# Two pieces of keys in every step, own norm by a 0/1 matrix, and the work ahead of the first product reordered

## The chip, the cores and the metric

The kernel runs on the 8 cores of one Trainium2 chip, the same program on each with its own data. The metric is device time in microseconds of the slowest core. Nothing is sent between the cores; all of them read their weights from the chip's memory (HBM).

## What is computed

One decoder layer on 512 tokens of width 2048, in float32. Of the reference, what matters here:

```python
c_act = jax.nn.silu(c)
mod = c_act @ w_ada[l] + b_ada[l]                  # 2048 x 6144
shift, scale, gate = jnp.split(mod, 3, axis=-1)
h = _rms_norm(x, pre_norm[l]) * (1.0 + scale[:, None]) + shift[:, None]
proj = h @ w_in[l]                                 # split into conv, forgetting and sparse attention parts
...
y = jnp.concatenate([y_a * jax.nn.silu(z_a), y_f * jax.nn.silu(z_f),
                     y_n * jax.nn.silu(z_n)], axis=-1) @ w_out[l]
x = x + gate[:, None] * _rms_norm(y, post_norm[l])
```

Keys and values are needed of all 512 tokens on every core; queries, gates and the output only of the core's own 64 tokens (66 with the halo of the convolution).

## The kernel before

**Stream.** All weights lie in one long array in the order of use, in units of at most 1024 columns (512 KB). SyncE alone issues their loads, in order, into 12 slots of `w_raw`: the load of unit u waits until unit u - 12 has been used (`ada_used` from VectorE or `unit_used` from TensorE). `load_order` (L159) writes the order.

**Steps.** The first stage is a loop of 16 steps k, one for each 128 rows of `w_in`. A step's stream has four "ada" units of 512 KB (two halves of scale and of shift for these 128 columns of h), the unit "first" (448 KB: 7 tiles of 128 columns of keys and values), and in some steps an "early" unit. `ada_unit` (L1159) multiplies a unit by the broadcast activation of c (`c_bc`) and sums it, on VectorE. After the fourth one, ScalarE makes `h_hi[k]` (L986), the rounded half of h, and h in full (L990); VectorE subtracts to get `h_lo[k]` (`h_low`, L1205). Each weight is split likewise: `hi_half` on ScalarE (L933), `lo_half` on VectorE (L1120). A product is three matmuls of 512 columns: hi x hi, hi x lo, lo x hi. `first(k)` (L631) adds 3 x 7 matmuls into banks 0 to 6, which stay open over all 16 steps.

**Early pieces.** Six more key tiles (`kw` 1 and `kf` 0 to 4) are made in the same stage. Only bank 7 is left for them, so each is summed in pieces: `EARLY` (L122) lists (step, tile, first k, last k), one piece of 4 to 8 k-tiles in each step from 3 on. `early(e)` (L648) waits on `early_out` until the piece before has left the bank; `early_sum` (L1178) copies or adds it to SBUF on VectorE. VectorE works in a fixed order: in step k, ada unit 0, `h_low(k-1)`, ada unit 1, low half of the early unit of k-1, ada unit 2, the sum of step k-2's piece, ada unit 3, low half of first(k). Five pieces (15 k-tiles) are left for a tail behind step 15, in banks 6, 5, 4, 7, 6, woven in the stream with four ada units of the gate.

**Own norm.** The core's own 66 tokens are loaded once more as columns (`xo_T`), issued behind the stream's unit 14. ScalarE squares them in step 2 (L939), TensorE sums over partitions with a matrix of ones (`own_sums`, 16 products), ScalarE takes the root in step 3 (L974), VectorE the reciprocal and the multiply of `xo_T` in step 5 (L1218, L1219).

**Start.** c is activated, spread to a diagonal `c_diag` on VectorE (L1134) and broadcast over the partitions by four matmuls with ones (L605); VectorE copies the result to `c_bc` (L1151). Four blocks of x are squared (L941), scaled (L1147), transposed on TensorE (L621) and copied to `xT` by VectorE (first block) and ScalarE.

**Behind the tail** come the units of three panels (values), the compression, own panels, attention and the output product, paced by the same 12 slots. The change touches none of them.

## Time and profile before

| | us |
|---|---|
| median of three timed runs | 507.0 |
| lowest, highest | 506.7, 557.45 |
| the profiled execution | 506.41 |
| its span on the slowest core (core 2) | 504.6 |
| spans of the eight cores | 495.6 to 504.6 |

Busy time, as a share of the span: TensorE 92%, its weight loads 62%, VectorE 58%, ScalarE 32%. The core reads 150.4 MB of HBM, 299 GB/s over the span. The highest of the three runs is one in which one half of the chip was disturbed. Rows of the trace are of core 2, times from the start of its span. A matmul's duration overlaps with the next one's: what counts is the distance from start to start. "Share" of the DMA engines can pass 1.00 in a short window by a few hundredths.

### The profile page before, as it was taken

The numbers are of one execution on the slowest core, as the hardware profiler recorded it, in microseconds if no ns is written. First come the engines' busy times: TensorE is split into PE (matmuls) and PEld (weight loads), VectorE is DVE, ScalarE is ACT, GpSimd is POOL, SyncE is SP. The second block draws the span as 40 slices with busy tenths as digits, with TensorE's granted clock in tenths as the row PEclk, the third lists the DMA queues.
The fourth block names the chain that finished last, engine by engine and source line by source line (L and its number), as shares of the span: only waits on it lengthen the run. The fifth ranks groups of instructions, "written<-read, shape, count | busy, mean of one in ns | idle before, by whom it ended". The sixth has DMA issues, their size and how long they took to land.

```text
span 504.6 us, 6080 instructions; the slowest of 8 cores (495.6 to 504.6 us)
## 1 busy us (share of the span) xinstructions
PE 465.3 (92%) x2296; PEld 310.8 (62%) x2296; DVE 294.1 (58%) x528; ACT 162.4 (32%) x269; POOL 1.4 (0%) x5
## 2 busy tenths in 40 slices
PE   1868979999999899899999999999999999999995
PEld 0556858788887776466555666666555575765341
DVE  2899887987998765113323388985747544231112
ACT  4663235454344421013121325553212321132212
POOL 0000000000000000000000000000000000000000
PEclk9988999999999999989999999999999999999998
DMA  7999997999999868999999999999999999997992
GB/s 217 326 330 327 320 331 243 319 315 296 317 323 322 280 199 189 295 341 337 301 342 337 300 270 330 324 323 337 308 325 328 322 313 319 334 327 221 205 399 104
DMA packets 47176, 151.34 MB, mean 300 GB/s; under 512 B 5493, under 2 KB 6533, under 8 KB 46636
## 3 DMA queue, kind: packets, MB, share of 16 engines
q1 hardware_dynamic: 46924, 150.68, 93.0%
q8 instruction: 18, 0.29, 0.3%
q10 hardware_dynamic: 192, 0.27, 0.1%
q14 instruction: 10, 0.08, 0.1%
q0 software_dynamic: 32, 0.01, 0.0%
HBM read 150.39 MB, written 0.55 MB: 299 GB/s over the span
## 4 chain that ended last, share of the span: by engine, by line
PE 69%; DMA 14%; DVE 10%; issue 3%; ACT 2%; SPq 1%; DVEq 0%
DMA w_raw<-stream 13%; PE bank L594 12%; PE bank L729 11%; PE bank L596 11%; PE bank L595 11%; PE bank L750 6%; DVE w_raw L1174 4%; DVE w_lo L1120 3%; PE bank L639 3%; PE bank L642 3%; PE bank L645 3%; PE bank L740 2%; DMA rel<-rel_bias 2%; PE bank L605 1%; PE bank L869 1%
## 5 line engine op out<-in xcount | busy, mean ns | idle before, releaser
L933 ACT ACTIVATE w_hi<-w_raw 128x512 fp32r<-128x512 f32 (+6 forms) x92 | 73.3, 797 | 207.2 <-DMA w_raw<-stream 188.9
L1120 DVE TENSOR_TENSOR w_lo<-w_raw,w_hi 128x512 fp32r<-128x512 f32 (+6 forms) x92 | 82.2, 899 | 80.8 <-ACT w_hi L933 80.3
L594 PE MATMUL bank<-w_hi,h_hi 128*128 128x512 f32 (+1 forms) x192 | 73.2, 381 | 3.5 <-DVE w_lo L1120 3.5
L596 PE MATMUL bank<-w_hi,h_lo 128*128 128x512 f32 (+1 forms) x192 | 68.8, 358 | 0.0
L595 PE MATMUL bank<-w_lo,h_hi 128*128 128x512 f32 (+1 forms) x192 | 68.7, 358 | 0.0
L729 PE MATMUL bank<-w_raw,xo_mix 128*64 128x512 f32 (+2 forms) x288 | 66.0, 561 | 0.0
L594 PEld LDWEIGHTS bank<-w_hi,h_hi 128*128 128x128 f32 x192 | 36.4, 189 | 29.7 <-issue 20.0
L594 PE MATMUL bank<-h_hi,w_hi 128*128 128x512 f32 x112 | 45.4, 405 | 5.0 <-DVE kw L1187 1.9
L596 PE MATMUL bank<-h_hi,w_lo 128*128 128x512 f32 x112 | 44.3, 396 | 0.0
L595 PE MATMUL bank<-h_lo,w_hi 128*128 128x512 f32 x112 | 44.2, 394 | 0.0
L596 PEld LDWEIGHTS bank<-w_hi,h_lo 128*128 128x128 f32 x192 | 36.4, 190 | 5.7
L595 PEld LDWEIGHTS bank<-w_lo,h_hi 128*128 128x128 f32 x192 | 36.5, 190 | 4.5 <-issue 0.2
L639 PE MATMUL bank<-h_hi,w_hi 128*128 128x512 f32 x112 | 30.8, 417 | 5.8 <-ACT h_hi L986 5.7
L750 PE MATMUL bank<-w_raw,zs 128*64 128x512 f32 x128 | 30.8, 602 | 0.0
L729 PEld LDWEIGHTS bank<-w_raw,xo_mix 128*64 128x64 f32 x288 | 17.1, 136 | 21.4 <-issue 17.6
L594 PEld LDWEIGHTS bank<-h_hi,w_hi 128*128 128x128 f32 x112 | 21.4, 191 | 14.0 <-issue 3.7
L1174 DVE CUSTOM_DVE_ANT_0 w_raw<-w_raw,c_bc,b 128x1024 f32<-128x1024 f32 x16 | 21.5, 1344 | 13.8 <-DMA w_raw<-stream 13.8
L645 PE MATMUL bank<-h_lo,w_hi 128*128 128x512 f32 x112 | 28.1, 390 | 1.5 <-DVE h_lo L1208 1.5
L642 PE MATMUL bank<-h_hi,w_lo 128*128 128x512 f32 x112 | 29.1, 400 | 0.0
L639 PEld LDWEIGHTS bank<-h_hi,w_hi 128*128 128x128 f32 x112 | 21.8, 198 | 11.7 <-issue 4.1
L1174 DVE CUSTOM_DVE_ANT_0 w_raw<-w_raw,c_bc,b_gate 128x1024 f32<-128x1024 f32 x16 | 21.4, 1339 | 8.2 <-DMA w_raw<-stream 8.2
L642 PEld LDWEIGHTS bank<-h_hi,w_lo 128*128 128x128 f32 x112 | 22.1, 197 | 5.0
(202 smaller groups left out, 550.8 us busy)
## 6 DMA issues: line engine op xcount, KB each, us to landing
w_raw<-stream SPq DMA_DIRECT2D x224, 512.0 KB, 9.5
w_raw<-stream SPq DMA_DIRECT2D x34, 256.0 KB, 9.5
w_raw<-stream SPq DMA_DIRECT2D x18, 448.0 KB, 9.2
x_sb<-x SPq DMA_DIRECT2D x4, 1024.0 KB, 11.9
w_raw<-stream SPq DMA_DIRECT2D x7, 384.0 KB, 6.0
w_raw<-stream SPq DMA_DIRECT2D x8, 274.0 KB, 7.5
w_raw<-stream SPq DMA_DIRECT2D x8, 262.0 KB, 8.4
bias_t<-t_rows SPq DMA_DIRECT2D x6, 128.0 KB, 4.8
```

The costliest lines, as they stand in the source:

```text
L594: pe.matmul(dst, a_hi, b_hi, start=first, stop=False)
L595: pe.matmul(dst, a_hi, b_lo, start=False, stop=False)
L596: return pe.matmul(dst, a_lo, b_hi, start=False, stop=last)
L639: pe.matmul(bank[m][:, :], hi[:, cs[m]], h_hi[:, k, :], start=k == 0, stop=False)
L642: pe.matmul(bank[m][:, :], lo[:, cs[m]], h_hi[:, k, :], start=False, stop=False)
L645: mm = pe.matmul(bank[m][:, :], hi[:, cs[m]], h_lo[:, k, :], start=False, stop=k == KT - 1)
L729: mm = pe.matmul(dst[rows, 0:n], xo_mix[:, k, 0:OWN], raw(w)[:, ws], start=k < 2, stop=k >= KT - 2)
L740: mm = pe.matmul(bank[6 - a][rows, w1 * CMP_HID:(w1 + 1) * CMP_HID], tokens, raw(w)[:, cs], start=r < 2, stop=r >= CMP_STRIDE - 2)
L750: mm = pe.matmul(bank[half][n * OWN:(n + 1) * OWN, :], zs[:, m, :], raw(w)[:, n * S:(n + 1) * S], start=i == 0, stop=i == KT - 1)
L933: act.activation(split(w)[0], raw(w), ACT.Copy).then_inc(hi_done, 1)
L1120: dve.tensor_tensor(lo, raw(w), hi.bitcast(F32), ALU.subtract).then_inc(lo_done, 1)
L1174: dve.tensor_tensor_reduce(src, src, c_bc[:, half * HALF:(half + 1) * HALF], scale, mid[:, i:i + 1] if half else bias, ALU.mult, ALU.add, ...
```

## The change

- Pieces: `plan_pieces` makes the list by a rule: one piece in step 1, two in every step from 2 on, of at most 4 k-tiles, the tiles in turn; step 16, the tail, takes what is left. The k-tiles of steps 1 to 15 are then 2, 5, 7, 7, 6, 6, ... 6 (before, from step 3: 4, 5, 6, 7, 8, 8, 6, 6, 6, 6, 6, 7, 6), and the tail has pieces of 3, 2, 2, 1, 1 (before 5, 4, 3, 2, 1).
- Both pieces of a step come in one load unit. The first of two (`FRONT`) is multiplied inside `first(k)`, behind its hi x hi products, and counts in a semaphore of its own; the second behind `first(k)`. Both use bank 7.
- VectorE's order in step k is ada unit 0, `h_low(k-1)`, ada unit 1, front sum of k-1, ada units 2 and 3, back sum of k-1, low half of the pieces of k, low half of first(k). ScalarE rounds all units of a step ahead of `h_hi`.
- The stream has the step's fourth ada unit behind its other units.
- Own norm: the sums of the squares are those of x's rows, which the start has anyway. A 0/1 matrix (`own_sel`, 512 x 66, on the chip as 128 x 264) picks the core's rows; scaled by `rstd` and multiplied by ones (4 products instead of 16) it gives 1/norm of each own token in all partitions.
- Start: the small loads go ahead of x; c is spread by 16 matmuls with the activated column as a broadcast weight and the identity as the moving side, ahead of the bias product; the copies of `c_bc` come ahead of x's scaling; one ada unit is taken ahead of the last block of x; ScalarE's copies of the second block go behind the last square.

```diff
-EARLY = [(3, 0, 0, 4), (4, 1, 0, 5), (5, 2, 0, 6), (6, 3, 0, 7), (7, 4, 0, 8), (8, 5, 0, 8),
-         (9, 0, 4, 10), (10, 1, 5, 11), (11, 2, 6, 12), (12, 3, 7, 13), (13, 4, 8, 14), (14, 5, 8, 15), (15, 0, 10, 16),
-         (KT, 1, 11, 16), (KT, 2, 12, 16), (KT, 3, 13, 16), (KT, 4, 14, 16), (KT, 5, 15, 16)]
+def plan_pieces():
+    made, pieces = [0] * len(EARLY_TILES), []
+    turn = itertools.cycle(range(len(EARLY_TILES)))
+    for step in range(1, KT):
+        if step >= 2:
+            t = next(turn)
+            pieces.append((step, t, made[t], min(step, made[t] + PIECE_MOST)))
+            made[t] = pieces[-1][3]
+        t = next(turn)
+        pieces.append((step, t, made[t], min(step + 1, made[t] + PIECE_MOST)))
+        made[t] = pieces[-1][3]
+    rest = sorted((made[t], t) for t in range(len(EARLY_TILES)) if made[t] < KT)
+    return pieces + [(KT, t, k0, KT) for k0, t in rest]
+PIECE_MOST = 4
+EARLY = plan_pieces()
...
+EARLY_UNITS = [[e for e in range(NE) if EARLY[e][0] == step] for step in range(1, KT)] + [[e] for e in range(NE - N_TAIL, NE)]
+UNIT_OF = {e: u for u, pieces in enumerate(EARLY_UNITS) for e in pieces}
+FRONT = [pieces[0] for pieces in EARLY_UNITS if len(pieces) == 2]
...
+        return [("early", (u,), sum(EARLY[e][3] - EARLY[e][2] for e in pieces) * P)
+                for u, pieces in enumerate(EARLY_UNITS) if EARLY[pieces[0]][0] == step]
...
-        units += [("ada", (n, half), HALF) for half in range(2) for n in (KT + k, k)]
-        units += [("first", (k,), FIRST_W)] + early(k)
+        ada = [("ada", (n, half), HALF) for half in range(2) for n in (KT + k, k)]
+        units += ada[:3] + [("first", (k,), FIRST_W)] + early(k) + ada[3:]
...
+LO_ORDER = [w for ws in STEP_W for w in ws[1:] + ws[:1]]
+LO_ORDER += SPLIT_W[len(LO_ORDER):]
...
-            load_x(0)
             sp.dma_start(cols[:, :], columns).then_inc(cols_in, 16)
             sp.dma_start(cst[:, :], consts).then_inc(const_in, 16)
+            load_x(0)
             sp.dma_start(hot[:, :], onehot).then_inc(misc_in, 16)
             sp.dma_start(rel[0:BUCKETS, :], rel_bias).then_inc(misc_in, 16)
             for s in range(1, ST):
                 load_x(s)
+            sp.dma_start(sel[:, :, :].rearrange("p s n -> p (s n)"), own_sel).then_inc(sel_in, 16)
...
+            pe.wait_ge(c_ready, 1)
+            for n in range(4):
+                for i in range(4):
+                    mm = pe.matmul(bank[n][:, i * P:(i + 1) * P], c_act[:, 4 * n + i:4 * n + i + 1].to_broadcast([P, P]), ident,
+                                   start=True, stop=True)
+                mm.then_inc(c_mm, 1)
...
-                pe.wait_ge(x_sq, ST + 1)
-                for k in range(KT):
-                    mm = pe.matmul(bank[7][:, 0:HALO], ones, xo_mix[:, k, :], start=k == 0, stop=k == KT - 1)
+                pe.wait_ge(own_picked, 1)
+                for s in range(ST):
+                    mm = pe.matmul(bank[7][:, 0:HALO], ones, sel[:, s, :], start=s == 0, stop=s == ST - 1)
...
+                for e in FRONT:
+                    if EARLY[e][0] == k:
+                        early(e)
                 pe.wait_ge(*lo_of(w))
...
+                if e in FRONT:
+                    mm.then_inc(front_mm, 1)
+                else:
+                    mm.then_inc(unit_used, 1)
...
+            own_sums()
             for k in range(KT):
                 first(k)
-                if k == OWN_SUM:
-                    own_sums()
                 for e in range(NE):
-                    if EARLY[e][0] == k:
+                    if EARLY[e][0] == k and e not in FRONT:
                         early(e)
...
-                if s == 2:
-                    turned_x(1)
+            turned_x(1)
             turned_x(2)
             turned_x(3)
...
-                act.activation(own_rstd[:, 0, :], bank[7][:, 0:HALO], ACT.Sqrt, scale=1.0 / D,
-                               bias=eps_c[:, :]).then_inc(x_std, 1)
+                act.activation(own_rstd[:, 0, :], bank[7][:, 0:HALO], ACT.Copy).then_inc(own_spread, 1)
...
-                hi_half(STEP_W[k][0])
+                for w in STEP_W[k]:
+                    hi_half(w)
...
-            fence(dve.tensor_tensor(c_act[:, :], cols[:, R_C:R_C + KT], c_tmp[:, :], ALU.mult))
-            dve.wait_ge(const_in, 16)
-            dve.tensor_tensor(c_diag[:, :, :], c_act[:, :].rearrange("p (k n) -> p k n", n=1).to_broadcast([P, KT, P]),
-                              ident.rearrange("p (k n) -> p k n", k=1).to_broadcast([P, KT, P]),
-                              ALU.mult).then_inc(diag_done, 1)
+            dve.tensor_tensor(c_act[:, :], cols[:, R_C:R_C + KT], c_tmp[:, :], ALU.mult).then_inc(c_ready, 1)
...
+            for s in range(ST):
+                if s == ST - 1:
+                    ada_unit(0)
+                dve.wait_ge(x_std, s + 1)
+                fence(dve.reciprocal(rstd[:, s:s + 1], rstd[:, s:s + 1]))
+                dve.tensor_scalar(x_sb[:, s, :], x_sb[:, s, :], rstd[:, s:s + 1], None, ALU.mult).then_inc(xn_done, 1)
+                if s == 0:
+                    for b in range(4):
+                        dve.wait_ge(xT_mm, b + 1)
+                        dve.tensor_copy(*xT_quarter(0, b)).then_inc(xT_dve, 1)
+            dve.wait_ge(sel_in, 16)
+            dve.tensor_tensor(sel[:, :, :], sel[:, :, :], rstd[:, :].rearrange("p (s n) -> p s n", n=1)
+                              .to_broadcast([P, ST, HALO]), ALU.mult).then_inc(own_picked, 1)
...
+            def front_sum(step):
+                for e in FRONT:
                     if EARLY[e][0] == step:
                         early_sum(e)
+            def back_sum(step):
+                for e in range(NE - N_TAIL):
+                    if EARLY[e][0] == step and e not in FRONT:
+                        early_sum(e)
+            def step_halves(step):
+                back_sum(step - 1)
+                for w in STEP_W[step][1:] + STEP_W[step][:1]:
+                    lo_half(w)
...
                 for q in range(ADA_PER):
-                    ada_unit(ADA_PER * k + q)
+                    if k + q > 0:
+                        ada_unit(ADA_PER * k + q)
                     if k == OWN_NORM and q == 0:
-                        dve.wait_ge(x_std, ST + 1)
-                        fence(dve.reciprocal(own_rstd[:, :, :], own_rstd[:, :, :]))
+                        dve.wait_ge(own_spread, 1)
+                        dve.wait_ge(x_in[ST], 16)
                         dve.tensor_tensor(xo_T[:, :, :], xo_T[:, :, :], own_rstd[:, :, :].to_broadcast([P, KT, HALO]),
                                           ALU.mult).then_inc(own_normed, 1)
                     if q == H_AT and k >= 1:
                         h_low(k - 1)
-                    if q == EARLY_LO_AT and k >= 1:
-                        for w in STEP_W[k - 1][1:]:
-                            lo_half(w)
-                    if q == FLUSH_AT and k >= 2:
-                        early_sums(k - 2)
-                lo_half(STEP_W[k][0])
+                    if q == FRONT_AT and k >= 1:
+                        front_sum(k - 1)
+                step_halves(k)
```

## Rows read from the trace of the kernel before

**Rows 1.** Page, part 1: busy us (share of the span) xinstructions by engine.

```profile
PE 465.3 (92%) x2296; PEld 310.8 (62%) x2296; DVE 294.1 (58%) x528; ACT 162.4 (32%) x269; POOL 1.4 (0%) x5
```

**Rows 2.** Busy by stage; last columns: granted clock, DMA share, GB/s.

```profile
36.00:72.00 36.00, 31.84 (x143) 25.13 (x141) 31.15 (x51) 12.00 (x16) 0.00 (x0) 0.94 1.00 324
72.00:84.00 12.00, 10.82 (x41) 8.77 (x42) 11.36 (x18) 5.77 (x8) 0.00 (x0) 0.86 0.74 240
84.00:168.00 84.00, 83.32 (x363) 67.43 (x361) 71.08 (x103) 36.84 (x63) 0.00 (x0) 1.00 0.99 317
168.00:200.00 32.00, 28.82 (x125) 22.27 (x127) 21.64 (x35) 10.31 (x18) 0.00 (x0) 1.00 0.70 210
200.00:245.00 45.00, 42.57 (x204) 25.38 (x201) 10.74 (x18) 6.72 (x10) 0.00 (x0) 0.96 1.00 316
```

**Rows 3.** TensorE's waits, 33 to 199 us: total us, times, longest us.

```profile
PE bank L639 <- ACT h_hi L986: 5.7, 2, 3.9
PE bank L594 <- DVE w_lo L1120: 2.1, 3, 0.8
PE bank L594 <- DVE kw L1187: 1.9, 1, 1.9
```

**Rows 4.** The chain, 186 to 216 us: start us, us, what.

```profile
195.77 0.47 PE bank L594
...
198.74 1.01 PE bank L729 x4
...
200.27 12.08 DMA w_raw<-stream
...
213.78 0.50 PE bank L594
```

**Rows 5.** ScalarE's timeline, rounding of first; in brackets idle time, releaser.

```profile
72.27 0.95 ACT L933 ACTIVATE w_hi<-w_raw 128x896 fp32r<-128x896 f32 x1 [6.55 <-DMA w_raw<-stream]
...
131.85 0.96 ACT L933 ACTIVATE w_hi<-w_raw 128x896 fp32r<-128x896 f32 x1 [6.72 <-DMA w_raw<-stream]
...
168.49 0.95 ACT L933 ACTIVATE w_hi<-w_raw 128x896 fp32r<-128x896 f32 x1 [5.61 <-DMA w_raw<-stream]
```

**Rows 6.** TensorE's timeline: own sums, and start of step 15.

```profile
53.10 3.68 PE L628 MATMUL bank<-xo_mix,cst 128*128 128x66 f32 x32
...
174.00 1.75 PE L639 MATMUL bank<-h_hi,w_hi 128*128 128x512 f32 x7
```

**Rows 7.** VectorE's timeline: step 5's multiply, and step 12.

```profile
67.45 1.26 DVE L1219 TENSOR_TENSOR xo_T<-xo_T,own_rstd 128x1056 f32<-128x1056 f32 x1
...
135.92 0.69 DVE L1208 TENSOR_TENSOR h_lo<-x_mix,h_hi 128x512 fp32r<-128x512 f32 x1
136.53 1.28 DVE L1174 CUSTOM_DVE_ANT_0 w_raw<-w_raw,c_bc,cols 128x1024 f32<-128x1024 f32 x1
...
137.73 0.96 DVE L1120 TENSOR_TENSOR w_lo<-w_raw,w_hi 128x768 fp32r<-128x768 f32 x1
138.60 1.35 DVE L1174 CUSTOM_DVE_ANT_0 w_raw<-w_raw,c_bc,half_sc 128x1024 f32<-128x1024 f32 x1
...
139.87 0.69 DVE L1189 TENSOR_TENSOR kf_early<-bank,kf_early 128x512 f32<-128x512 f32 x1
140.47 1.28 DVE L1174 CUSTOM_DVE_ANT_0 w_raw<-w_raw,c_bc,half_sh 128x1024 f32<-128x1024 f32 x1
```

**Rows 8.** VectorE's timeline in the tail.

```profile
179.57 1.28 DVE L1243 COPY kv<-bank 128x512 f32<-128x512 f32 x2
183.04 0.69 DVE L1189 TENSOR_TENSOR kw<-bank,kw 128x512 f32<-128x512 f32 x1 [2.19 <-PE bank L596]
...
194.34 0.69 DVE L1189 TENSOR_TENSOR kf_early<-bank,kf_early 128x512 f32<-128x512 f32 x1 [1.00 <-PE bank L596]
194.94 0.68 DVE L1120 TENSOR_TENSOR w_lo<-w_raw,w_hi 128x512 fp32r<-128x512 f32 x1
```

**Rows 9.** TensorE's timeline: first product of step 0.

```profile
33.13 3.00 PE L639 MATMUL bank<-h_hi,w_hi 128*128 128x512 f32 x7 [3.87 <-ACT h_hi L986]
```

More of the change, by code:

```diff
@@ L357, with layer_program @@
     RAW_AT.append(16 + (RAW_AT[_u - NRAW] if _u >= NRAW else 0))
[L360 removed]
+def layer_program(nc, x, x_own, own_cols, own_sel, columns, b_forget, w2_k, w2_v, rel_bias, stream, consts, causal_in, onehot, out):
     ctx = ExitStack()
@@ L601, in _ @@
             pe.matmul(bank[5][0:HN, 0:OWN], rel[:, :], hot[:, S:], start=True, stop=True).then_inc(t5_mm, 1)
-            pe.wait_ge(const_in, 16)
-            pe.wait_ge(diag_done, 1)
-            for n in range(4):
-                pe.matmul(bank[n][:, :], ones, c_diag[:, 4 * n:4 * n + 4, :].rearrange("p k n -> p (k n)"),
-                          start=True, stop=True).then_inc(c_mm, 1)
             pe.wait_ge(vec_done, 1)
@@ L1140, in _ @@
                               ALU.mult).then_inc(biases_done, 1)
+            for n in range(4):
+                dve.wait_ge(c_mm, n + 1)
+                dve.tensor_copy(c_bc[:, n * S:(n + 1) * S], bank[n][:, :]).then_inc(c_spread, 1)
             dve.wait_ge(t5_mm, 1)
```

101 lines of the change are left out of this document (46 added, 55 removed).

## The prediction

> **What bounds the kernel now.** I read the page's busy times first: TensorE has work in 92% of the span [rows 1], so what can be won is idle TensorE time or time at the lower clock. The table by stage says where that lies [rows 2]. From 36 to 72 us the DMA engines are full (share 1.00, 324 GB/s) and TensorE works 31.84 of 36 us at a clock of 0.94. From 72 to 84 the DMA share falls to 0.74. From 84 to 168 both are full (83.32 of 84 us, share 0.99). From 168 to 200, the end of the step loop and its tail, TensorE loses 3.2 us and DMA falls to 0.70, which is 32 x 0.30 = 9.6 us of transfers not made. From 200 to 245 DMA is full again, TensorE idles 2.4 us and has a clock of 0.96.
>
> The waits of TensorE say why [rows 3]: h_hi 5.7 us (the data come late), low halves in the tail 2.1 us, and 1.9 us on the first sum of a key piece. The chain of waits gives the tail and what it costs later [rows 4]: the first panel unit starts at 195.77, a load issued at 200.27 lands 12.08 us later, and its product starts at 213.78. I take that as the price of the DMA dip of 168 to 200: the slots were held by pieces that waited, and the burst afterwards is paced by DMA. Last, the ScalarE timeline shows when each step's first unit landed, since its rounding waited on DMA every time [rows 5]: 72.27 for step 5, 131.85 for step 11, 168.49 for step 15. Four steps in 36.64 us: 9.16 us a step. So the stream paces the steps before too, and TensorE runs some us behind it; step 15 starts on TensorE at 174.00 [rows 6].
>
> **The start of the kernel (moves, costed at nothing).** TensorE's first step product starts at 33.13 [rows 9]. Removed are one VectorE product for c_diag and 8 passes of 512 columns; added are 32 passes of 128 columns, as many columns in all; the copies of c_bc stand ahead of the x rows. One ada unit (1.3 us) is taken ahead of the last x row, and on ScalarE the second tile's copies go behind the last square. I expect step 0's product 0 to 2.5 us earlier. That is worth nothing by itself: the DMA share is 1.00 from 36 us [rows 2] and the later steps wait for their loads. In the DMA queue the small loads pass the first x block and the 0/1 matrix (128 x 264 words, 132 KB, 0.4 us at 324 GB/s) stands ahead of all weights; that 0.4 us is paid. If the start went wrong by a few us, steps 1 and 2, with 27 and 36 matmuls in 8 to 10 us of loads, would take it up.
>
> **Own norm.** Removed: 32 passes on TensorE (3.68 us, [rows 6]), a square and a root on ScalarE, a reciprocal on VectorE. Added: 8 passes (a quarter, 0.9 us) ahead of step 0, one VectorE product of 264 columns, one ScalarE copy. The multiply of xo_T (1.26 us on VectorE [rows 7]) stays in step 5. The 3.68 us stood between steps 2 and 3, where TensorE would have waited for data: worth 0 in the time.
>
> **The pieces.** Counting k-tiles of the plan: before, steps 3 to 15 hold 4, 5, 6, 7, 8, 8, 6, 6, 6, 6, 6, 7, 6 and the tail 15. After, steps 1 to 15 hold 2, 5, 7, 7 and then 6 each, the tail 9. The sum is 96 both times; a tile is 3 matmuls. A matmul goes every 0.227 us (12 of them from 195.77 to 198.74, the first 0.47 [rows 4]), so a step of 7 + 6 tiles is 39 x 0.227 = 8.85 us of TensorE. Its loads are 2496 + 6 x 64 = 2880 KB, 2.95 MB, at 324 GB/s 9.1 us, which agrees with the 9.16 above. VectorE's step, from start to start [rows 7]: four ada units 2 x (1.27 + 1.20) = 4.94, h_lo 0.61, low half of the pieces 0.87, low half of first (896 words for 768) about 1.0, and now two sums of 0.60 instead of one: 8.6 us. Three engines within 6% of each other.
>
> They are also chained, and this is the step I lean on. Both pieces of a step use bank 7. Call A the end of a step's last ada unit. TensorE starts that step at about A + 1.0 (h_hi on ScalarE and two handoffs) and ends it 8.85 later. The back piece's sum stands on VectorE behind the next step's last ada unit and ahead of both low halves, so if TensorE isn't done by then VectorE stands still. Writing d for how late TensorE ends behind A of the next step: the next interval is 8.65 + d, and d becomes about 1.05 - d. The mean interval is (8.65 + 9.85)/2 = 9.25 us. The front sum is ready in time (VectorE reaches it about 6.2 us behind A, TensorE wants the bank at 7.8). So a step costs 9.25 by this loop and 9.1 by the stream. Bounds: 9.1 (stream alone), and 9.25 plus four handoffs a step; a handoff from VectorE to TensorE takes 0.15 us (low half over at 195.62, product at 195.77 [rows 4, 8]), so at most 9.8.
>
> Step 5: first unit landed at 72.27; the new stream carries up to there 18 tiles more and the matrix, 1284 KB = 1.31 MB, 4.1 us: 76.3 for its last ada unit. TensorE starts 2.3 us later, plus about 2 for the multiply of xo_T and the two steps of 42 matmuls (9.5 us each): 80.5. Ten steps of 9.25: step 15 starts at 173.0, against 174.00. **Gain 1.0.** (With 9.1 and no slip: 76.3 + 91 + 2.3 = 169.6, gain 4.4. With 9.8: 178.5, loss 4.5.)
>
> **The tail.** It has 27 matmuls instead of 45, 4.1 us less, but VectorE orders it. After first(15), which now includes the front piece (S + 6.8, S the start of step 15): three copies 1.95 (0.69 and 1.28), the back sum at S + 8.9 as before (183.04 is S + 9.0 [rows 8]), two gate units, low half, sum, gate unit, low half, sum, gate unit, low half, sum, low half, sum, low half of the panel. Added with the durations of [rows 7, 8] it ends at S + 19.3; before, the low half of 194.94 led to 195.77, S + 21.8. The difference is where VectorE waited for long pieces of TensorE (1.00 us at 194.34, and once more like it) and shorter low halves. **Gain 2.4**, between 0 (same chain) and 4.1.
>
> **After the tail.** The dip of 9.6 us [rows 2] shrinks: the stream reaches the tail about when it did (167.3 against 168.49), carries 6 tiles less there, and slots come free 2 to 3 us sooner behind the start of step 15. I count 4 us of lost transfers instead of 9.6, so the load of the chain lands some 7 us earlier and TensorE only 3.4. The 2.1 us of the 2.4 idle that stood ahead of 213.78 go, and most of what the lower of the two clocks (1.2 and 2.4 GHz) took behind it: 0.96 over 45 us is 45 x 0.04 = 1.8 us, of which I take 1.1. **Gain 3.2**, between 0 and 3.9. From 245 us on nothing is changed and TensorE has work all the time, so the shift should carry to the end.
>
> One rule speaks against the plan. In the trace a second piece can't start before the sum of the first has left bank 7, which cost 1.9 us at step 5 [rows 3]. The Trainium skill (PSUM — Partial Sum Buffer, Summary: rules for kernel authors) says to read PSUM in a different bank from the one that matmuls write. By that rule the two pieces of a step should lose time at each of their two turns, which is rival C; the sum above lets both turns hide but for 0.15 us a step.
>
> **Sum.** 1.0 + 2.4 + 3.2 = 6.6 us off the profiled execution: span 504.6 to 498.0, its time 506.41 to 499.8. The median is 0.6 us above that execution: 507.0 to 500.4.
>
> **Rivals.** (B) The loop doesn't bind and the stream does: gain 4.4 + 2.4 + 3.2 = 10.0, 497.0; with a tail that TensorE paces, 4.1 instead of 2.4, 495.3. For it: the stream is at share 0.99. Against it: VectorE's 8.6 us of 9.1 leave no room for a wait. (C) Slower: the turns of bank 7. Each piece waits until VectorE, in its fixed order, takes the other out, and VectorE waits for TensorE. At 10.2 us a step step 15 starts 9.5 us later than I say, so 500.4 + 9.5 = 509.9, or 511 if the low clock comes back; it decides from 9.9 us a step on (6.6/10 more than 9.25). For it: the 1.9 us of such a wait now [rows 3]. Against: the front sum has 1.6 us to spare. (D) No change: what is won up to 200 us is given back, because DMA is full after the tail and carries the same bytes; only the 0.6 to 1 us of fewer dips stays, 506. For it: share 1.00 from 200 to 245, 0.99 before. Against: 200 to 245 moved 316 GB/s where 324 were to be had, and the dip is what made that stretch wait.
>
> **How the numbers follow.** Forecast 0.54, B 0.16, C 0.12, D 0.18. A measurement of this kernel tells about 2% from no change, 10.1 us: faster is below 496.9, slower above 517.1. B lies on that line, mostly beyond it with a shorter tail: 0.11, and the forecast's lower edge adds 0.04, so faster 0.15. C reaches 517 only from 10.9 us a step: 0.04. The rest, 0.81, is within 2%. The forecast's own range is 497 to 504; with C and most of D taken in, 495.5 to 508.
>
> **What would show it.** Right: steps 6 to 15 of TensorE 9.1 to 9.4 us apart with small idle pieces that end on h_hi; step 15 at 172 to 174; the panel's first product 19 to 20 us behind it; DMA share above 0.8 from there to 200; no clock below full between 200 and 245. Rival B: step 15 before 171. Rival C: back pieces that wait for a front sum, steps of 10 us. Rival D: the start of the panel earlier, the end not. The forecast is wrong first of all if VectorE's order meets waits that I took as hidden, or if the stream's slots, held until a piece is done, starve DMA within the steps.

## The result, and the profile after

The changed kernel takes 509.11 us (median) against 506.85 of the kernel before: ratio 1.0067 [1.0049, 1.0085]. It is a loss, and though it is under 2%, the time lies outside the range of 495.5 to 508.0, where 500.4 had been forecast. The profiled execution's slowest core is core 3, span 507.0 (core 2 and 504.6 before).

Page, part 1, of the changed kernel (answers to [rows 1]):

```profile
PE 465.1 (92%) x2296; PEld 310.6 (61%) x2296; DVE 301.1 (59%) x545; ACT 163.4 (32%) x270; POOL 1.4 (0%) x5
```

By stage, core 3 (answers to [rows 2]):

```profile
36.00:72.00 36.00, 30.33 (x121) 23.69 (x119) 27.31 (x45) 11.94 (x16) 0.00 (x0) 0.91 0.98 303
72.00:84.00 12.00, 10.85 (x47) 8.48 (x46) 11.95 (x17) 3.32 (x4) 0.00 (x0) 1.00 0.97 293
84.00:168.00 84.00, 79.53 (x341) 62.88 (x340) 75.35 (x114) 37.95 (x63) 0.00 (x0) 1.00 0.99 301
168.00:200.00 32.00, 27.51 (x115) 20.65 (x114) 26.72 (x43) 10.91 (x21) 0.00 (x0) 1.00 0.82 244
200.00:245.00 45.00, 43.45 (x216) 25.31 (x215) 10.94 (x18) 6.71 (x10) 0.00 (x0) 1.00 1.00 313
```

The dips of DMA at 72 and 168 us are smaller, as I said (the share went from 0.74 to 0.97 and from 0.70 to 0.82). But from 84 to 168 us TensorE has lost 3.8 us of work (83.32 to 79.53), and the stream, with a share as high as before, moves 301 GB/s where it moved 317. TensorE's waits, 33 to 199 us (answers to [rows 3]), and below them the DMA queue's own, 0 to 200 us, of the changed kernel and then of the kernel before:

```profile
PE bank L675 <- ACT h_hi L1024: 11.3, 9, 4.1
PE bank L628 <- DVE w_lo L1154: 4.4, 7, 1.9
```

```profile
SPq L587 <- PE bank L684: 86.8, 16, 10.2
SPq L587 <- PE bank L630: 29.4, 17, 2.7
```

```profile
SPq L553 <- PE bank L596: 63.7, 15, 6.9
SPq L553 <- PE bank L645: 44.8, 16, 7.2
```

TensorE waits nine times for the data h_hi, before twice. SyncE (SP) waits 116 us of these 200 for a slot that TensorE holds, not much more than the 108 us before. What changed is which slot: 87 us now go to that of the first product (line 684), where before 64 went to those of pieces (line 596) and 45 to the first product's (line 645). The chain from step 15 to behind the panel's start (line 628 at 198.42; answers to [rows 4, 6]):

```profile
168.61 0.33 SPq L587
168.98 7.42 DMA w_raw<-stream
176.42 1.28 DVE w_raw L1192
177.75 0.82 ACT h_hi L1024
178.62 1.89 PE bank L675 x7
...
194.40 1.25 DVE w_raw L1192
196.02 0.47 PE bank L628
...
196.99 0.69 DVE kf_early L1226
197.68 0.61 DVE w_lo L1154
198.42 0.47 PE bank L628
...
202.96 11.15 DMA w_raw<-stream
214.13 0.64 ACT w_hi L975
214.79 0.70 DVE w_lo L1154
215.54 0.50 PE bank L628
```

A freed slot (168.61), a load, the last ada unit, h_hi, step 15: the stream's last unit of the step arrives late, and step 15 starts at 178.62 where I had said 173.0.

The slot of 168.61 is that of step 13's pieces, which is free only when TensorE ends that step. A full step has six units, so twelve slots hold two steps. The last ada unit now stands behind the step's pieces in the stream, and SyncE issues its load only after it has waited for the slot of the pieces two steps back. In the kernel before it stood ahead of them, and its load waited only for the pieces three steps back. From the issue of this load to VectorE's use of it pass 11.7 us in the kernel before and 7.2 in the changed one (mean over the cores, steps 6 to 15), and the unit lands 1.2 and 0.4 us ahead of its use. Step 15 on core 4, issue and use, first before (the second of the two issues), then after (the second again):

```profile
157.92 0.92 SPq L553 DMA_DIRECT2D w_raw<-stream  x2
170.22 1.27 DVE L1174 CUSTOM_DVE_ANT_0 w_raw<-w_raw,c_bc,half_sh 128x1024 f32<-128x1024 f32 x1
```

```profile
168.47 0.80 SPq L587 DMA_DIRECT2D w_raw<-stream  x2
175.89 1.28 DVE L1192 CUSTOM_DVE_ANT_0 w_raw<-w_raw,c_bc,half_sh 128x1024 f32<-128x1024 f32 x1
```

One core misleads. In both kernels the cores' spans lie 9 to 10 us apart (495.6 to 504.6 before, 497.4 to 507.0 after), and the slowest isn't the same one. So I read starts on TensorE's timeline on all eight cores and use means from here on: the first product of steps 0, 5 and 15, (step 15 - step 5)/10, the panel's first product, how far it lies behind step 15, and from it to the end of the span. The ratio is to the kernel before on the same chip. The times in the other columns are not: the runs were spread over several chips, on which the kernel before takes from about 500 to 507 us, and the changed kernel's own step is 9.52 on one and 9.45 on another (a_again, below). Between two rows a difference of 0.1 us a step, or of 2 us in a start, can be the chip's.

Where a ratio is missing, or a mean is over some of the cores, the other times or cores ran at a lower granted clock and are left out.

| kernel | 0 | 5 | 15 | a step | panel | tail | rest | ratio |
|---|---|---|---|---|---|---|---|---|
| before | 32.7 | 78.0 | 172.4 | 9.44 | 194.2 | 21.8 | 305.7 | 1 |
| after | 31.3 | 81.5 | 176.7 | 9.52 | 196.7 | 20.1 | 306.3 | 1.0067 |
| a_slot13 | 30.9 | 80.4 | 174.3 | 9.40 | 194.2 | 19.9 | 303.2 | 1.0005 |
| b_slot13 | 32.6 | 75.9 | 168.8 | 9.29 | 190.6 | 21.8 | 304.4 | 0.9946 |
| a_lo_first | 30.7 | 79.3 | 172.4 | 9.31 | 192.5 | 20.1 | 305.2 | 1.0048 |
| a_one_even | 30.7 | 76.7 | 182.4 | 10.57 | 205.6 | 23.2 | 305.6 | 1.0302 |
| a_old_pieces | 30.7 | 76.1 | 185.8 | 10.98 | 209.0 | 23.2 | 305.1 | 1.0368 |
| a_half_ada | 30.8 | 76.7 | 174.0 | 9.73 | 194.9 | 20.9 | 304.9 | 1.0071 |
| b_half_ada | 32.9 | 74.9 | 167.8 | 9.30 | 190.2 | 22.4 | 305.6 | 0.9973 |
| a_two_banks | 30.7 | 79.9 | 174.7 | 9.47 | 194.7 | 20.1 | 304.7 | - |
| a_sum_last (cores 0 to 5) | 31.5 | 80.3 | 174.7 | 9.44 | 194.7 | 20.0 | 305.5 | 1.0027 |
| a_sum_last13 | 31.1 | 79.5 | 171.2 | 9.17 | 191.1 | 19.9 | 305.6 | 0.9921 |
| a_start_only | 30.8 | 76.9 | 172.8 | 9.58 | 194.6 | 21.8 | 306.5 | 1.0038 |
| a_start_only13 (cores 0, 1, 6, 7) | 31.2 | 77.5 | 171.1 | 9.36 | 192.9 | 21.8 | 306.1 | - |

The rest is 303 to 306.5 us, though the panel starts anywhere from 190 to 209: what is lost up to the panel is lost for good. With twelve slots the rest is 304.7 to 306.5, with thirteen 303.2 to 306.1, so a part of what a slot gives may come behind the panel.

### The profile page after: what moved, and what is told of

Same layout as the page of the kernel before. It is cut to its first block, busy times and chain, and to the rows that moved or that the text cites. A ratio compares the mean times of both kernels' runs of the same rounds, so it can differ in the third digit from the quotient of the medians.

```text
span 507.0 us, 6120 instructions; the slowest of 8 cores (497.4 to 507.0 us)
## 1 busy us (share of the span) xinstructions
PE 465.1 (92%) x2296; PEld 310.6 (61%) x2296; DVE 301.1 (59%) x545; ACT 163.4 (32%) x270; POOL 1.4 (0%) x5
## 4 chain that ended last, share of the span: by engine, by line
PE 56%; DMA 23%; DVE 13%; SPq 3%; ACT 2%; issue 2%; DVEq 0%
DMA w_raw<-stream 23%; PE bank L628 10%; PE bank L771 10%; PE bank L629 9%; PE bank L630 9%; DVE w_raw L1192 6%; DVE w_lo L1154 4%; PE bank L792 4%; PE bank L675 3%; PE bank L681 3%; PE bank L684 3%; SPq L587 2%; PE bank L782 2%; ACT h_hi L1024 1%; PE bank L805 1%
## 5 line engine op out<-in xcount | busy, mean ns | idle before, releaser
L975 ACT ACTIVATE w_hi<-w_raw 128x512 fp32r<-128x512 f32 (+7 forms) x94 | 73.7, 787 | 194.3 <-DMA w_raw<-stream 175.0
L1154 DVE TENSOR_TENSOR w_lo<-w_raw,w_hi 128x896 fp32r<-128x896 f32 (+5 forms) x94 | 81.2, 881 | 83.8 <-ACT w_hi L975 83.5
L628 PE MATMUL bank<-h_hi,w_hi 128*128 128x512 f32 x112 | 45.1, 403 | 3.7 <-DVE w_lo L1154 3.7
L675 PE MATMUL bank<-h_hi,w_hi 128*128 128x512 f32 x112 | 32.8, 436 | 13.5 <-ACT h_hi L1024 13.4
L630 PE MATMUL bank<-h_hi,w_lo 128*128 128x512 f32 x112 | 43.9, 392 | 0.0
L675 PEld LDWEIGHTS bank<-h_hi,w_hi 128*128 128x128 f32 x112 | 21.8, 205 | 22.9 <-ACT h_hi L1024 18.6
L792 PE MATMUL bank<-w_raw,zs 128*64 128x512 f32 x128 | 31.5, 604 | 0.5 <-DMA w_raw<-stream 0.5
L681 PE MATMUL bank<-h_hi,w_lo 128*128 128x512 f32 x112 | 28.1, 390 | 0.0
L1192 DVE CUSTOM_DVE_ANT_0 w_raw<-w_raw,c_bc,half_sh 128x1024 f32<-128x1024 f32 x16 | 20.5, 1282 | 9.3 <-DMA w_raw<-stream 9.3
L1024 ACT ACTIVATE h_hi<-xT,mod_sh,mod_sc 128x512 fp32r<-128x512 f32 x16 | 13.0, 814 | 35.9 <-DVE mod_sh L1192 35.9
## 6 DMA issues: line engine op xcount, KB each, us to landing
x_sb<-x SPq DMA_DIRECT2D x4, 1024.0 KB, 11.3
```

Source lines behind the costliest of these rows:

```text
L628: pe.matmul(dst, a_hi, b_hi, start=first, stop=False)
L630: return pe.matmul(dst, a_lo, b_hi, start=False, stop=last)
L675: pe.matmul(bank[m][:, :], hi[:, cs[m]], h_hi[:, k, :], start=k == 0, stop=False)
L681: pe.matmul(bank[m][:, :], lo[:, cs[m]], h_hi[:, k, :], start=False, stop=False)
L792: mm = pe.matmul(bank[half][n * OWN:(n + 1) * OWN, :], zs[:, m, :], raw(w)[:, n * S:(n + 1) * S], start=i == 0, stop=i == KT - 1)
L975: act.activation(split(w)[0], raw(w), ACT.Copy).then_inc(hi_done, 1)
```

## The experiments

### A thirteenth slot, and the order of VectorE

SBUF has room for one more slot of the stream, in both kernels:

```diff
-NRAW, NSPLIT = 12, 4
+NRAW, NSPLIT = 13, 4
```

> The changed kernel with 13 slots for the weight stream instead of 12 (nothing else; the result is the same). Theory S (the stream is the bound: its loads wait for slots that TensorE holds, so fewer are under way and less is moved): the stream moves more from 36 to 168 us, 315 to 325 GB/s instead of 301 to 311, steps 5 to 15 come 9.2 to 9.3 us apart instead of 9.4 to 9.7, and the time falls by 3 to 6 us, to 503 to 506. Theory L (the loop: VectorE's sum of the back piece waits for TensorE, TensorE for h_hi): the steps stay 9.4 to 9.7 us apart and the time stays at 509, plus or minus 1.

> The kernel before with 13 slots instead of 12. Theory S: the dip of the stream at 72 to 84 us and that of 168 to 200 us (shares 0.74 and 0.70) shrink by one load each, 1.5 us each, and the time falls by 1 to 4 us. Theory L says nothing on it; if TensorE's work is the bound from 84 us on, the time stays within 0.5 us of 506.9.

Measured: 1.0005 [0.9985, 1.0025] for the changed kernel, 0.9946 [0.9923, 0.9969] for the one before. The slot is worth 0.6% to the one and 0.5% to the other. As it gives both nearly the same, it does not explain why one is slower than the other: the changed kernel is 0.67% behind with twelve slots each, and still 0.6% with thirteen each. Its step is then 9.40 us, from 9.39 to 9.40 on every core: no longer paced by loads that come at other times on each core, but by something that repeats. VectorE's waits on core 4, 84 to 168 us, say by what. First before, then after, then a_slot13:

```profile
DVE w_raw L1174 <- DMA w_raw<-stream: 13.4, 12, 3.3
```

```profile
DVE kf_early L1226 <- PE bank L630: 2.7, 4, 0.8
DVE w_raw L1192 <- DMA w_raw<-stream: 2.0, 6, 0.5
DVE kw L1226 <- PE bank L630: 1.2, 2, 0.8
```

```profile
DVE kf_early L1226 <- PE bank L630: 4.6, 6, 1.3
DVE kw L1226 <- PE bank L630: 2.3, 3, 0.8
```

Before, VectorE waits for data, and 0.4 us for ScalarE. After, it stands in front of the sum of the back piece until TensorE is done with it. With the slot the wait for data is gone, and 6.9 us in nine steps of waiting for TensorE are left, 0.77 a step: 8.62 of VectorE's work and 0.77 make the 9.40. The timeline of a_slot13 shows one such turn:

```profile
115.33 1.28 DVE L1192 CUSTOM_DVE_ANT_0 w_raw<-w_raw,c_bc,half_sh 128x1024 f32<-128x1024 f32 x1
116.53 0.08 DVE L1192 DVE_READ_ACCUMULATOR2_ANT mod_sh<- 128x1 f32 x1
117.17 0.69 DVE L1226 TENSOR_TENSOR kf_early<-bank,kf_early 128x512 f32<-128x512 f32 x1 [0.56 <-PE bank L630]
117.78 1.95 DVE L1154 TENSOR_TENSOR w_lo<-w_raw,w_hi 128x768 fp32r<-128x768 f32 x2
119.65 1.34 DVE L1192 CUSTOM_DVE_ANT_0 w_raw<-w_raw,c_bc,b 128x1024 f32<-128x1024 f32 x1
```

The two low halves (x2) stand behind that wait, though they don't need the sum. The step of TensorE that the sum waits for, on the same core, its first and its last row:

```profile
107.97 1.89 PE L675 MATMUL bank<-h_hi,w_hi 128*128 128x512 f32 x7
116.75 0.39 PE L630 MATMUL bank<-h_hi,w_lo 128*128 128x512 f32 x1
```

It ends at 117.14, and the sum starts at 117.17. a_lo_first puts one of the low halves ahead of the sum, with twelve slots:

```diff
-                back_sum(step - 1)
-                for w in STEP_W[step][1:] + STEP_W[step][:1]:
+                for w in STEP_W[step][1:]:
                     lo_half(w)
+                back_sum(step - 1)
+                lo_half(STEP_W[step][0])
```

> The changed kernel with one thing moved on VectorE: the low half of a step's pieces (0.87 us) stands ahead of the sum of the back piece of the step before, instead of behind it. Theory L: the wait of that sum for TensorE (0.3 to 1.1 us a step) is covered by the low half, the steps come 0.2 to 0.4 us closer, and the time falls by 2 to 4 us. Theory S: the time stays within 1 us of 509, as the loads still come when they come.

Measured: 1.0048 [1.0025, 1.0071], steps of 9.31. The step is 0.2 us shorter, but on another chip, and the ratio does not tell it from the changed kernel's. The whole move, both low halves ahead of the sum, with twelve slots and with thirteen:

```diff
-                back_sum(step - 1)
                 for w in STEP_W[step][1:] + STEP_W[step][:1]:
                     lo_half(w)
+                back_sum(step - 1)
```

> The changed kernel with one move on VectorE: the sum of the back piece of the step before stands behind both low halves of the new step, not ahead of them. Theory 1, the standstill of VectorE in front of that sum (0.4 to 1 us a step) is what lengthens the loop: the sum is then always ready when VectorE comes to it, about 2.5 us behind the last ada unit, and TensorE wants the bank 2.6 us behind it, so nothing waits; VectorE's work is 8.6 us a step, TensorE's 8.85, the stream's 9.1 at 324 GB/s and 9.7 at the 303 that the changed kernel had. Steps of 9.2 to 9.4 (9.52 unmoved, 9.31 with the low half of the pieces alone ahead of the sum), step 15 at 172 to 174 (176.7), ratio 1.000 to 1.004. Theory 2, it is the twelve slots, which thin the stream: the move changes nothing, steps of 9.5, ratio 1.005 to 1.009.

> The same move and a thirteenth slot. With theory 1 both limits of the loop are gone but TensorE's own work and the stream: steps of 9.0 to 9.15 us (9.40 with the slot alone), step 15 at 170 to 171.5, the first product of the panel at 190 to 191.5, ratio 0.992 to 0.997. With theory 2 the slot alone counts: 9.40, ratio 1.000. If steps are 9.1 and the ratio is still 1.000, then the loop is not what ends the kernel, and what is won in it is given back behind the tail (rival D).

Measured: 1.0027 [1.0005, 1.0049] with twelve slots (steps of 9.44 us), and **0.9921 [0.9896, 0.9947]** with thirteen: 9.17 us a step, the panel at 191.1. Of VectorE's waits from 84 to 168 us only this is left on core 4:

```profile
DVE w_raw L1192 <- DMA w_raw<-stream: 4.8, 7, 1.3
```

With thirteen slots the move alone takes 0.8% off (1.0005 to 0.9921), and with twelve 0.4% (1.0067 to 1.0027). So VectorE's wait in front of the back sum is shown as a cause, and with thirteen slots it is more than the whole loss of 0.6%. The slot and the move together take 1.5% off the changed kernel. Beside the kernel before with the same thirteen slots (0.9946) that is 0.25% better, and the two intervals overlap. The step came out 0.02 above what I had expected for theory 1, and the ratio at the low edge of its range.

What is left with twelve slots is the late unit. In a_sum_last the last ada unit lands at the moment of its use in 56 of 60 steps (steps 6 to 15, six cores). In the changed kernel it does so in 40 of 80, and there the cores differ: on cores 1 and 6 it lands 0.8 and 0.9 us ahead and their steps are 9.40 and 9.39 us, the bare loop of a_slot13; on the other six it is late in 2 to 10 of the ten steps, and their steps are 9.49 to 9.70. No run gives the changed kernel the old order of the stream, with the fourth ada unit ahead of the pieces, and nothing else. So how much that order costs by itself stays open; it is the rival that was left untested.

### The loop without the stream, and the turns of the bank

Both kernels once more, with half of each ada unit not loaded (of the edit only the load is shown; on VectorE each unit becomes two passes over the loaded half):

> The changed kernel with half of each ada unit of the step loop and its tail left unloaded: VectorE goes twice through the half that is loaded, so its work is the same to within some 0.1 us a unit, but the scale and shift it makes are not those of the reference. The stream carries 1 MB less a step, which at 324 GB/s is 5.9 us a step instead of 9.1, and so bounds nothing. Theory 1, VectorE and TensorE hold each other in a loop: the steps still take 9.4 us (that is what every core showed with a thirteenth slot), at least 9.3, on every core alike. Theory 2, the stream paces the steps: they fall to what TensorE works in one, 39 x 0.227 = 8.85 us, up to 8.95. The start: if steps 1 to 4 take 10.2 us each because of the loop they still do, and step 5 starts at 80; if the stream makes them that long it starts at 77 or sooner.

> The kernel before with the same edit (half of each ada unit of the step loop unloaded, VectorE goes twice through the loaded half; scale and shift are then not those of the reference). Theory 1, with one piece a step VectorE has 0.6 us less to do and no sum that waits for the piece just before it, so without the stream's bound TensorE paces: steps of 8.85 to 9.0 us (9.44 with the stream, 9.29 with a thirteenth slot), 4 to 5 us less over steps 5 to 15 than the changed kernel with the same edit. Theory 2, VectorE's chain binds here as well: the steps stay at 9.25 or more. Then the second piece does not make the loop.

```diff
+                if u in A_OF and u < WEIGHTS[EARLY_AT[-1]]:
+                    n = n // 2
+                    src = src[:, 0:n]
                 sp.dma_start(w_raw[:, u % NRAW, 0:n], src).then_inc(raw_in[u % NRAW], 16)
```

Core 4, 84 to 168 us, the changed kernel's edit, then the other's:

```profile
84.00:168.00 84.00, 79.09 (x338) 62.50 (x338) 80.66 (x179) 38.22 (x66) 0.00 (x0) 1.00 0.64 199
```

```profile
84.00:168.00 84.00, 84.00 (x372) 69.55 (x371) 77.67 (x176) 40.00 (x68) 0.00 (x0) 1.00 0.65 206
```

With the DMA engines a third idle, the changed kernel's steps do not fall to 8.85 us; they are 9.73, and VectorE has work 96% of the time. The edit was dearer than I had said: a pass over 512 columns takes 0.67 to 0.73 us from start to start, so a unit takes 0.14 to 0.2 us more and a step 0.7. Taken off, 9.0 is left, so this run bounds the loop between 9.0 and 9.7 and no closer. The pair says more than the run: with a third of the DMA engines' time free the changed kernel is still 1% behind the kernel before (1.0071 and 0.9973). So it is not the stream alone that puts it behind, though VectorE's dearer work weighs more on the changed kernel. And with the same edit the kernel before has TensorE busy for the whole 84 us. Its steps of 9.30 are TensorE's own work, since 66 k-tiles of pieces fall into these ten steps there and 60 here: (210 + 198) x 0.227 = 92.6. My expectation of 8.85 to 9.0 for it had overlooked that, though I had listed the tiles in the prediction. So the changed kernel has 18 matmuls, 4.1 us, less to do in steps 5 to 14 than the kernel before, and does not take less time for them (9.52 and 9.44 us a step).

The last run of this group gives each of a step's two pieces a bank of its own (the lines that free bank 6, by adding the first product's seventh tile into bank 5, are not shown):

> The changed kernel with a bank of its own for each of the two pieces of a step: the front piece stays in bank 7, the back piece goes to bank 6, and the seventh tile of the first product is added into bank 5, so that the keys of that tile and of the sixth are not those of the reference; the work of every engine is the same. TensorE then waits for no sum before a piece except its own of the step before. Theory 1, what costs is that VectorE stands in front of the back sum, in its fixed order: nothing changes, steps of 9.45 to 9.6 us, ratio to before 1.002 to 1.009. Theory 2 (rival C of the prediction), the turns of the one bank cost: steps of 9.2 us or less, 3 us or more off the changed kernel, ratio below 1.000.

```diff
-            return TAIL_BANKS[EARLY_AT[e] - TAIL_W[0]] if EARLY_AT[e] >= TAIL_W[0] else 7
+            return TAIL_BANKS[EARLY_AT[e] - TAIL_W[0]] if EARLY_AT[e] >= TAIL_W[0] else 7 if e in FRONT else 6
```

Measured: steps of 9.47 us, tail 20.1, as the changed kernel has them. Its two times that can be compared, 505.69 and 506.79, are about 1% above the kernel before's on that chip, so nothing was won. TensorE's turns on bank 7 cost nothing that this shows, and the first half of rival C falls. Its other half, VectorE waiting for TensorE, is what the rows of waits name: 6.8 us on core 4 from 84 to 168 us in this run, 6.9 in a_slot13. The rule of the Trainium skill that the prediction set behind rival C (PSUM — Partial Sum Buffer, Summary: rules for kernel authors) would have matmuls and reads in different banks; two banks for the two pieces gained nothing here.

### One piece a step

> The changed kernel with one piece a step from step 1 on instead of two (2, 3, 4, 5, 6, 7, then 6 k-tiles a step, tail 2, 1, 5, 4, 3): same start, own norm and stream order, no front piece, one sum less on VectorE in each step, first's slot free 2 us sooner. Theory S: the stream moves more than with two pieces, steps 9.2 to 9.3 us apart, the time 503 to 507. Theory L: VectorE has 0.6 us less a step and no second turn of bank 7, so steps are 9.2 us apart too; the two differ in where the waits end: on the stream under S, on the sum of the piece under L. If the two pieces were not the cause, it stays at 508 to 510.

> The changed kernel with the key pieces of before: one piece a step, from step 3 on, 15 tiles left for the tail. The new start, the own norm by the 0/1 matrix, the new order of the stream and of VectorE stay. Theory 1, the loss comes from the second piece of a step (VectorE stands still in front of the back sum, once a step, until TensorE is done with it): without it the steps take 9.3 us (mean of steps 5 to 15 over the cores; 9.52 with two pieces), step 5 starts about 77 us (81.5 with the 18 tiles more), step 15 about 170.5, and the tail is the long one again, 21.8 us (20.1). The time is that of before within 1.5 us, ratio 0.997 to 1.003. Theory 2, the loss comes from the new order of the stream and of the start (the last ada unit of a step lands behind the keys, so the slots of its step are held longer): the steps still take 9.5 us, step 15 starts at 173 or later and the ratio stays at 1.005 or more.

```diff
-EARLY = plan_pieces()
+EARLY = [(3, 0, 0, 4), (4, 1, 0, 5), (5, 2, 0, 6), (6, 3, 0, 7), (7, 4, 0, 8), (8, 5, 0, 8), ...]
```

(a_one_even has such a list too, of one piece a step from step 1 on, six k-tiles and fewer.) Measured: 1.0302 [1.0272, 1.0333] and 1.0368 [1.0351, 1.0385]. On a_one_even every theory missed: 9.2 to 9.3 us a step was expected, or the time of the changed kernel, and it is 10.57. On a_old_pieces both missed, by 12 to 15 us at step 15. TensorE's waits of a_one_even on core 4, 33 to 199 us:

```profile
PE bank L683 <- DVE w_lo L1156: 13.4, 13, 1.2
```

Once a step TensorE waits for the low half of first. The timeline of a_old_pieces on core 4, TensorE and then VectorE:

```profile
109.23 1.75 PE L677 MATMUL bank<-h_hi,w_hi 128*128 128x512 f32 x7
112.31 1.88 PE L683 MATMUL bank<-h_hi,w_lo 128*128 128x512 f32 x7 [1.33 <-DVE w_lo L1156]
114.18 1.88 PE L686 MATMUL bank<-h_lo,w_hi 128*128 128x512 f32 x7
```

```profile
109.43 0.69 DVE L1226 COPY kf_early<-bank 128x512 f32<-128x512 f32 x1 [3.78 <-PE bank L632]
110.04 2.22 DVE L1156 TENSOR_TENSOR w_lo<-w_raw,w_hi 128x1024 fp32r<-128x1024 f32 x2
112.17 1.34 DVE L1194 CUSTOM_DVE_ANT_0 w_raw<-w_raw,c_bc,b 128x1024 f32<-128x1024 f32 x1
```

VectorE waits 3.78 us for the end of a long back piece (109.2), sums, and only then makes both low halves; TensorE has done the seven products of line 677 by 110.9 and waits 1.33 us for the low half of first. Now each waits for the other once a step, and the step is 10.98 us, the same on all cores. This is the same order of VectorE as in the changed kernel. There the front piece stands between the high and the low product of first and covers those 1.3 us; that is what the second piece is for. So the new order on VectorE needs two pieces a step, and the change can't be taken apart the way I had tried: neither run says what the second piece costs. The kernel with the old pieces **and** the old orders is the next one.

### The start and the own norm alone

a_start_only takes the pieces, the order of the stream and ScalarE's and VectorE's order in the steps from the kernel before, the start and own norm from the changed one:

```diff
-        units += ada[:3] + [("first", (k,), FIRST_W)] + early(k) + ada[3:]
+        units += ada + [("first", (k,), FIRST_W)] + early(k)
...
-                    if q == FRONT_AT and k >= 1:
-                        front_sum(k - 1)
-                step_halves(k)
+                    if q == 1 and k >= 1:
+                        for w in STEP_W[k - 1][1:]:
+                            lo_half(w)
+                    if q == 2 and k >= 2:
+                        back_sum(k - 2)
+                lo_half(STEP_W[k][0])
```

> The kernel before with the new start and the new own norm alone: the pieces, the order of the stream and the orders of ScalarE and VectorE in the step loop are those of before. I had costed both at nothing. Theory 1: step 0 starts 1.3 us earlier (31.4), but the stream paces steps 3 to 5, step 5 starts at 77 to 78.5 as before (78.0), and the ratio is 0.997 to 1.002. Theory 2, the start is worth what it wins, because TensorE's 3.7 us of own sums and its early idle time count: step 5 at 75 or before, ratio 0.994 or less. Theory 3, the start costs (weights begin later behind the small loads and the matrix): step 5 at 79 or later, ratio 1.003 or more.

> The same with a thirteenth slot, the version that I take for the fastest: the slot alone gave the kernel before 0.995. If the start is worth nothing it is 0.995 here too; if the slot had only made up for the dip around step 5 (DMA share 0.74 from 72 to 84 us) that the new start avoids already, it is no better than the start alone. Steps 5 to 15 stand at 9.25 to 9.3 us each, because 66 k-tiles of pieces fall into these ten steps, and (210 + 198) x 0.227 = 92.6 us is TensorE's own work in them.

Measured: 1.0038 [1.0013, 1.0063] with twelve slots. No theory had both this ratio and this start of step 5 (76.9). Beside the kernel before, which was not traced in the same round, step 5 starts 1.1 us earlier and step 15 0.3 us later; I had given the matrix of 132 KB 0.4 us, and the rest of the 1.9 us is not placed. With thirteen slots no ratio came out: one time, 501.67, can be compared, with about 505.2 of the kernel before there, a ratio of 0.993 without an interval. The last runs, all on one chip, put the question again:

> The kernel before with thirteen slots, once more, as the measure for the next two: 0.995 as on the first chip (0.9946), steps of 9.3 us, the panel's first product at 190.6 in the mean over the cores.

> The kernel before with thirteen slots and the new start and own norm, nothing else. Theory 1, the start is worth nothing and the 1.0038 is the 132 KB of the matrix ahead of all weights and the measurement's own spread: ratio 0.994 to 0.998, panel at 190.5 to 191.5. Theory 2, the start costs by what follows from it (TensorE comes earlier to steps 1 to 4, whose loads are not there, and stands idle where it worked): ratio 0.998 to 1.001, panel at 192 to 193, steps of 9.36 as the four undisturbed cores had.

> The changed kernel with thirteen slots and the back sum behind both low halves. It has the same start as the run above, so against it the two pieces a step show alone. Theory 1, with the standstill gone they are worth what their shorter tail wins, 20 us for 21.8: ratio 0.991 to 0.994, 0.002 to 0.004 below the kernel before with thirteen slots. Theory 2, they are worth nothing: the same as it within 0.002.

> The changed kernel itself, beside the others on one chip: ratio 1.005 to 1.008, steps of 9.5, panel at 196.7. From the panel's first product to the end it should take what the others take, 305 to 306 us in the mean over the cores: then the whole loss was made by then.

On this chip one time each of start13_again and of the kernel before can be compared: 498.0 and 500.28, ratio 0.995, without an interval. The means over the comparable cores of the profiled executions are:

| kernel | cores | 5 | 15 | a step | panel | rest | span |
|---|---|---|---|---|---|---|---|
| b13_again | 0, 1, 4, 5 | 75.3 | 168.1 | 9.27 | 189.8 | 303.6 | 493.4 |
| start13_again | 0, 1, 4, 5 | 75.7 | 168.3 | 9.26 | 190.1 | 304.1 | 494.2 |
| start13_again | 6, 7 | 74.7 | 167.5 | 9.28 | 189.3 | 303.4 | 492.7 |
| sum13_again | 6, 7 | 78.8 | 168.7 | 8.98 | 188.6 | 302.6 | 491.2 |
| a_again | 0, 1, 4, 5 | 80.4 | 174.9 | 9.45 | 194.9 | 305.4 | 500.3 |

The start alone moves the panel by 0.3 us with thirteen slots: theory 1, worth nothing. On the same two cores the mended pieces (sum13_again) are 1.5 us better than start13_again, 0.3%, and that fits the ratios of the other chips (0.9921 to 0.9946, whose intervals overlap). It rests on two cores of one execution, so this gain is likely but not shown. Neither ratio that had been expected for sum13_again and a_again came out. The changed kernel itself is 6.9 us behind the old one with a thirteenth slot.

## Why the prediction was wrong, by its own steps

The sum said 6.6 us off; the cores' mean span went up by 3.1 (499.9 to 503.0) and the slowest core's by 2.4. The 9.7 to 9.8 us between, by terms of the table of means:

- **The loop (gain 1.0; measured a loss of 4.3): the step I leaned on failed by its size.** Its mechanism was right: VectorE standing in front of the back sum, once a step. a_slot13 shows it bare, at 9.40 us against my 9.25; the wait is 0.77 us a step, where 9.25 allows 0.63. The term that was too small is TensorE's part. I had 39 matmuls at 0.227 from start to start, 8.85, but a sum that waits needs the last matmul's end: from 107.97 to 117.14 it is 9.17. With the 8.62 of VectorE and the 1.0 ahead of TensorE's start this gives (8.62 + 1.0 + 9.17)/2 = 9.40. (The prediction's "1.05 - d" is a slip: its own 9.85 and 8.65 give 1.20 - d, and only that gives 9.25.)

  The stream was mis-sized too. I priced it by its bytes, at 9.1, and not by when the load of the last ada unit is issued. With VectorE's wait out of the way, that unit sets steps of 9.44 with twelve slots (a_sum_last), and 9.17, close to the 9.1 by bytes, with thirteen. The loop and the late unit together gave 9.52 for my 9.25, 2.7 us in ten steps.

  The other 2.6 us of this term lie elsewhere. Step 5 came 3.5 us later than before, where the sum had 2.2 (80.5 against 78.3): 1.3 more. From 36 to 72 us the stream moved 303 GB/s in the mean over the cores, before 324; but on another chip the changed kernel has step 5 at 80.4 (a_again), and how much of the 1.3 is the chip's stays open. The last 1.3 is core 2: it took 9.57 us a step before ((174.00 - 78.31)/10), the mean core 9.44, so I measured my 9.25 against a slow one.
- **"The stream's slots, held until a piece is done, starve DMA within the steps"** stood among the ways to fail, and "VectorE's order meets waits that I took as hidden" too. The second came: moving the sum gives 0.4% with twelve slots and 0.8% with thirteen. The first is there in the late units, but a slot gives the kernel before 0.5% as well as the changed one 0.6%. In the new `first` the front piece stands ahead of the low product, so the slot of first is held some 2 us longer behind the step's start than before (three k-tiles x 3 x 0.227). I had counted its release in the tail and nowhere in the steps. The Trainium skill (Perfetto Trace Analysis, Optimization Strategy) says that a gap which repeats on the engine that should be full can mean too little SBUF or PSUM for the next tile. The trace agrees with that only in part: TensorE waits nine times for h_hi on core 3, and with the thirteenth slot still seven times on the same core, 6.3 us for 11.3. What still repeats there comes of VectorE's order and of no missing buffer.
- **The tail (gain 2.4; measured 1.7).** Right but for 0.7 us. Four cores take 19.8 us for it and the other four 20.2 to 20.5, where I had 19.3. On core 3 (19.8) VectorE waits for a piece of TensorE ahead of the sum at 196.99, 0.32 us; this term had left out all such waits:

```profile
196.99 0.69 DVE L1226 TENSOR_TENSOR kf_early<-bank,kf_early 128x512 f32<-128x512 f32 x1 [0.32 <-PE bank L630]
```

- **After the tail (gain 3.2; measured a loss of 0.6): no such gain was there.** This is the other term that failed. The DMA dip shrank as said, to a share of 0.82, and the clock was 1.00. But what the dip had cost was read from core 2 alone: 2.1 us of waiting and a clock of 0.96. In the mean over the cores TensorE had work in 44.5 of these 45 us before, at 0.99, and in 44.3 after. Half a microsecond was to be won. And the wait did not go on core 3 (43.45 of 45, a load of 11.15 us in the chain). The reasoning that shifts carry to the end was right: panels from 188.6 to 209.0 us all have 302.6 to 306.5 behind them. Rival D falls.
- **The start and own norm (nothing).** Right with thirteen slots, where it was tested side by side. With twelve it is 1.0038, and whether that is the matrix's bytes, the smaller depth or the chip stays open.
- **Rival C (509.9)** named nearly the time, 509.11, by luck: it had steps of 10.2 us, and they were 9.52, and the turns of bank 7 that it priced cost nothing in a_two_banks. The rest of the loss came from the term after the tail, which it took over unchanged. Rival B had the stream as the only limit. VectorE's waits in a_slot13, all for TensorE and none for a load, speak against it.

## What to carry to other kernels

When two limits are within a few per cent of each other, taking one away shows little: here the slot alone gave 0.6%, the move alone 0.4%, and both 1.5%. Price each by itself before changing either. In a stream whose loads are issued in order into a fixed number of buffers, work out for each unit when its load can be issued, above all for the one that a step waits for. Do it again whenever a unit changes its place, or something is put between a buffer's first and last reader. When an engine waits for another's result, count to the end of the last instruction, not to its start. In a fixed order, put what another engine has not finished behind the work that is ready, and before pricing a wait from the slowest core, see whether the other cores have it.

## What I had not expected of the hardware

The share of busy time of the DMA engines hides how thin the stream is: 0.97 and 303 GB/s after, 1.00 and 324 before, from 36 to 72 us (means over the cores); 0.99 and 308 against 0.99 and 313 from 84 to 168. One more slot gave the kernel before 319 GB/s in the latter stretch at the same share, and 0.5% of its whole time.
